# Moving a side product from the first norm joint of a transformer layer to the second

**Trace summary.** One profiled execution on the slowest core, in us unless ns is written; L12 is line 12 of the kernel. 1 busy time (PEld: TensorE's weight loads), 2 busy tenths in 40 slices (PEclk: granted clock), 3 DMA queues, 4 the chain that ended last, 5 costly groups with the idle time before them and its releaser, 6 DMA issues. The chain is left out here.

```text
span 268.9 us, 3643 instructions; the slowest of 8 cores (265.1 to 268.9 us)
## 1 busy us (share of the span) xinstructions
PE 256.2 (95%) x1260; PEld 205.1 (76%) x1260; DVE 214.1 (80%) x273; ACT 187.4 (70%) x283; POOL 37.0 (14%) x45
## 2 busy tenths in 40 slices
PE   7789999999999899999999999999999999999990
PEld 6678897666677688789787768888888888888790
DVE  2099728889999658484789997989898989986974
ACT  5299349778489335264769898888889778774772
POOL 1010059101053000001030033030303000001000
PEclk9999999999999999999999999999999999999998
DMA  6999999896678107576269949999999999997002
GB/s 143 248 328 327 268 319 297 285 220 258 202 261 260 60 2 216 193 240 232 79 217 279 357 135 329 301 333 346 338 343 333 290 333 344 343 325 297 1 1 78
DMA packets 20050, 65.60 MB, mean 244 GB/s; under 512 B 2368, under 2 KB 3264, under 8 KB 20032
## 3 DMA queue, kind: packets, MB, share of 16 engines
q1 hardware_dynamic: 18416, 61.69, 70.7%
q10 hardware_dynamic: 1296, 3.02, 3.8%
q0 software_dynamic: 320, 0.66, 1.1%
HBM read 64.31 MB, written 0.53 MB: 241 GB/s over the span
## 5 line engine op out<-in xcount | busy, mean ns | idle before, releaser
L850 DVE TENSOR_TENSOR low<-raw,high 128x1024 fp32r<-128x1024 f32 (+2 forms) x110 | 132.3, 1231 | 20.9 <-ACT high L595 20.8
L595 ACT ACTIVATE high<-raw 128x1024 fp32r<-128x1024 f32 (+2 forms) x110 | 112.6, 1048 | 28.5 <-PE ps L1143 21.8
L1139 PE MATMUL ps<-high,hh 128*128 128x512 f32 (+2 forms) x116 | 48.4, 417 | 3.2 <-DVE hl L875 2.3
L1141 PE MATMUL ps<-low,hh 128*128 128x512 f32 (+2 forms) x116 | 43.1, 371 | 0.0
L1143 PE MATMUL ps<-high,hl 128*128 128x512 f32 (+2 forms) x116 | 42.9, 370 | 0.0
L1139 PEld LDWEIGHTS ps<-high,hh 128*128 128x128 f32 x116 | 21.9, 189 | 10.6 <-DVE low L850 3.9
L1139 PE MATMUL ps<-high,u_high 128*128 128x512 f32 x64 | 25.6, 401 | 0.0
L1143 PE MATMUL ps<-high,u_low 128*128 128x512 f32 x64 | 25.2, 394 | 0.0
L1141 PEld LDWEIGHTS ps<-low,hh 128*128 128x128 f32 x116 | 22.0, 190 | 4.2 <-issue 1.4
L1141 PE MATMUL ps<-low,u_high 128*128 128x512 f32 x64 | 25.1, 393 | 0.0
L1143 PEld LDWEIGHTS ps<-high,hl 128*128 128x128 f32 x116 | 21.9, 189 | 4.0
(11 more groups left out here) (220 smaller groups left out, 411.2 us busy)
## 6 DMA issues: line engine op xcount, KB each, us to landing
raw<-in_w_stream SPq DMA_DIRECT2D x105, 512.0 KB, 9.2
xt<-in_x_t SPq DMA_DIRECT2D x7, 256.0 KB, 11.2
gains<-in_gain_rows ACTq DMA_DIRECT2D x3, 512.0 KB, 7.3
raw<-in_w_stream SPq DMA_DIRECT2D x3, 416.0 KB, 11.1
w_q<-in_w_uq SPq DMA_DIRECT2D x1, 768.0 KB, 14.5
raw<-in_w_stream SPq DMA_DIRECT2D x2, 256.0 KB, 7.0
lb<-lb_kept POOLq DMA_DIRECT2D x1, 512.0 KB, 10.7
w_kv<-in_w_ukv SPq DMA_DIRECT2D x1, 512.0 KB, 15.8
```

What stands on the lines that cost most here:

```text
L595: act.activation(high[n % PAIRS][:, cols], raw[slot][:, cols], ACT.Copy).then_inc(high_made, 1)
L850: dve.tensor_tensor(low[n % PAIRS][:, cols], raw[raw_slot(n)[0]][:, cols], high[n % PAIRS][:, cols].bitcast(F32), ALU.subtract).then_inc(l ...
L1139: pe.matmul(out, act_high, w_high[:, cols], start=start, stop=False)
L1141: pe.matmul(out, act_high, w_low[:, cols], start=False, stop=False)
```

**Starting point.**

- time, median of 3 runs: 269.71 us (269.56 to 270.61)
- time of the profiled execution: 270.92 us
- its span on the slowest core: 268.9 us
- TensorE matmul busy: 256.2 us (95%)
- VectorE busy: 214.1 us (80%)
- ScalarE busy: 187.4 us (70%)
- GpSimd busy: 37.0 us (14%)
- moved by DMA: 65.60 MB, mean 244 GB/s

**Reference program.**

```python
mix = jnp.concatenate([a, r], axis=-1) @ w_o[i]      # a: attention, r: recurrent heads
x = x + rmsnorm(mix, norm_mix_post[i])               # first joint: x1
h = rmsnorm(x, norm_mlp_pre[i])
m = jnp.square(jax.nn.relu(h @ w_up[i])) @ w_down[i]
x = x + rmsnorm(m, norm_mlp_post[i])                 # second joint: x2
e = p[i] @ w_ple[i]                                  # the side product; p is an input
gate = jax.nn.sigmoid(x @ w_ple_gate[i])
x = x + rmsnorm(e * gate, norm_ple[i])
```

**Modification.**

- The two `ple` tiles leave the place between `wo` and `up`. They are loaded and split within the down stage, ahead of down tiles 10 and 24, into buffers of their own; the other tiles alone rotate through the four pairs.
- The side product runs behind the last down product, where the 12 dummies were. Its copies out of PSUM (ScalarE) come behind the split of x2. Where it was, TensorE gets 8 dummies (`mix_fill`).
- Up and gate products wait for the high parts of the activations first, and for the low parts ahead of the pass that reads them.
- The second joint's sum of two halves (with eps) moves from GpSimd to VectorE; the third up tile and the third gate tile are split earlier in their joints.
- In the middle, `decay.2` and `p_copy.1` change places with their neighbours, and the split of p (`p_high`, `p_low`) moves to the up stage.

```diff
-REST_FILL = 12
+MIX_FILL = 8
-KINDS = ["lat", "f", "g", "h", "q", "hg", "v", "wo", "ple", "up", "down", "gate"]
+KINDS = ["lat", "f", "g", "h", "q", "hg", "v", "wo", "up", "down", "ple", "gate"]
+PLE_AHEAD_OF = {10: 0, 24: 1}
...
+for j in range(COUNT["down"]):
+    TILES += [("ple", PLE_AHEAD_OF[j])] if j in PLE_AHEAD_OF else []
+    TILES.append(("down", j))
+TILES += [("gate", j) for j in range(COUNT["gate"])]
...
-    use.wo3 a_low.2 high.wo6 use.wo4 low.wo6 high.wo7 use.wo5 low.wo7 high.ple0 mix_sq.0 use.wo6
-    low.ple0 mix_gain.0 high.ple1 use.wo7 low.ple1 high.up0 low.up0
+    use.wo3 a_low.2 high.wo6 use.wo4 low.wo6 high.wo7 use.wo5 low.wo7 high.up0 mix_sq.0 use.wo6 low.up0 mix_gain.0
+    high.up1 use.wo7 low.up1
...
     up = FIRST["up"]
-    s += [("use", FIRST["ple"], None), ("mix_sq", 1), ("mix_root",), ("use", FIRST["ple"] + 1, None),
-          ("high", up + 1), ("ple_copy", 0)]
-    s += [("mix_gain", 1)] + [("x1", i) for i in range(PIECES)]
+    s += [("mix_sq", 1), ("mix_root",), ("mix_fill",), ("high", up + 2), ("mix_gain", 1)] + [("x1", i) for i in range(PIECES)]
     s += [("x1_turn", i) for i in range(PIECES)]
-    s += [("x1_high", 0), ("x1_high", 1), ("x1_low", 0), ("low", up + 1), ("x1_low", 1), ("high", up + 2), ("low", up + 2)]
+    s += [("x1_high", 0), ("x1_high", 1), ("x1_low", 0), ("low", up + 2), ("x1_low", 1)]
     s += [("x1_high", 2), ("x1_high", 3), ("x1_low", 2), ("x1_low", 3)]
...
-                s += [("ple_copy", 1), ("x1_sq",), ("x1_root",)]
+                s += [("x1_sq",), ("x1_root",)]
+            if (g, k) == (2, 0):
+                s += [("p_high",), ("p_low",)]
...
-    s += [("mlp_sq", 1), ("mlp_gain", 1), ("mlp_root",), ("rest_fill",)]
+    s += [("use", TILES.index(("ple", j)), None) for j in range(2)]
+    s += [("mlp_sq", 1), ("mlp_root",), ("mlp_gain", 1), ("high", FIRST["gate"] + 2)]
     s += [("x2", i) for i in range(PIECES)]
     for i in range(PIECES):
         s += [("x2_turn", i), ("x2_high", i), ("x2_low", i)]
-    split(FIRST["gate"] + 2)
+        if i == 2:
+            s += [("low", FIRST["gate"] + 2)]
+    s += [("ple_copy", 0), ("ple_copy", 1)]
...
                 elif kind == "mlp_root":
-                    root_of_parts(mlp_squared, 2, 2, 2)
+                    pool.wait_ge(mlp_eps, 1)
+                    pool.tensor_tensor(small["rstd_n"][:, 1:2], small["ssq_n"][:, 2:3], minus_half[:, 0:1],
+                                       ALU.pow).then_inc(n_rstd, 1)
...
                 for out, cols in outs:
                     pe.matmul(out, act_high, w_low[:, cols], start=False, stop=False)
+                if lows is not None:
+                    pe.wait_ge(*lows)
                 for out, cols in outs:
                     last = pe.matmul(out, act_low, w_high[:, cols], start=False, stop=stop)
...
-                    pe.wait_ge(b_low_made, k + 1)
-                    if g == 1:
-                        pe.wait_ge(e_copied, 2)
+                    if g == 0:
+                        pe.wait_ge(b_high_made, k + 1)
```

More of the change, by code:

```diff
@@ L54 @@
 STREAM_AT = {k: sum(COUNT[j] for j in STREAM_KINDS[:n]) for n, k in enumerate(STREAM_KINDS)}
-KINDS = ["lat", "f", "g", "h", "q", "hg", "v", "wo", "ple", "up", "down", "gate"]
-TILES = [(k, j) for j in range(KD // 2) for k in ("lat", "f")] + [(k, j) for k in KINDS[2:] for j in range(COUNT[k])]
+KINDS = ["lat", "f", "g", "h", "q", "hg", "v", "wo", "up", "down", "ple", "gate"]
+PLE_AHEAD_OF = {10: 0, 24: 1}
+TILES = [(k, j) for j in range(KD // 2) for k in ("lat", "f")]
+TILES += [(k, j) for k in ("g", "h", "q", "hg", "v", "wo", "up") for j in range(COUNT[k])]
+for j in range(COUNT["down"]):
+    TILES += [("ple", PLE_AHEAD_OF[j])] if j in PLE_AHEAD_OF else []
+    TILES.append(("down", j))
+TILES += [("gate", j) for j in range(COUNT["gate"])]
 NT = len(TILES)
@@ L86, in raw_slot, with uses_until, pair_of, uses_before_pair @@
     return slot, max((m for m in range(n) if slot_of(m) == slot), default=None)
+IN_PAIRS = [n for n in range(NT) if TILES[n][0] != "ple"]
+USE_ORDER = [n for n in IN_PAIRS if TILES[n][0] != "gate"] + [TILES.index(("ple", j)) for j in range(2)]
+USE_ORDER += [n for n in IN_PAIRS if TILES[n][0] == "gate"]
+def uses_until(n):
+    return USE_ORDER.index(n) + 1
+def pair_of(n):
+    return IN_PAIRS.index(n) % PAIRS
+def uses_before_pair(n):
+    i = IN_PAIRS.index(n)
+    return uses_until(IN_PAIRS[i - PAIRS]) if i >= PAIRS else 0
 RAW_USES = [sum(raw_slot(m)[0] == raw_slot(n)[0] for m in range(n + 1)) for n in range(NT)]
@@ L139 @@
     low.q0 use.h3 proj_act.3 proj_dve.3 high.q1 proj.4 q_rot high.q2 proj_act.4 proj.5 proj_dve.4 sig.3 use.q0
-    low.q1 proj_act.5 high.q3 proj_dve.5 proj.6 use.q1 decay.2 proj_act.6 high.hg0 proj.7 low.q2 proj.8 proj_act.7
+    low.q1 proj_act.5 high.q3 proj_dve.5 proj.6 use.q1 proj_act.6 high.hg0 proj.7 low.q2 decay.2 proj.8 proj_act.7
     decay.4 high.hg1 use.q2 proj_dve.8 proj.9 high.hg2 low.q3 proj.10 proj_dve.9 use.q3 low.hg0 proj.11 q_sig
@@ L144 @@
     ln.2 ln.1 value.1.1 low.v2 ln.3 value.1.2 max.0 exp.0 value.1.3 low.v3 max.1 exp.1 hg_mul value.1.4 log.2
[L145 to L158, removed]
@@ L159 @@
-    low.ple0 mix_gain.0 high.ple1 use.wo7 low.ple1 high.up0 low.up0
+    value.1.5 value.1.6 value.1.7 p_turn.0 log.1 p_copy.0 first.0 value.2.0 p_turn.1 p_copy.1 first.1 value_read.1
+    mix_keys.1 value.2.1 pv.0 score.2 k_sum max.2 exp.2 value.2.2 pv.1 score.3 level.0 max.3 exp.3 grow_keys.0
+    mix_keys.2 value.2.3 p_turn.2 level.1 pick.0 p_copy.2 value.2.4 p_turn.3 grow.0 p_copy.3 value.2.5 log.3 pv.2
+    score.4 max.4 exp.4 late_loads grow_keys.1 mix_keys.3 value.2.6 pv.3 score.5 level.2 pick.1 max.5 exp.5 grow.1
@@ new lines @@
+    value.2.7 job.3 value_read.2 job_exp.3 p_turn.4 p_copy.4 own_load value.3.0 p_turn.5 p_copy.5 kd.3 grow_keys.2
+    mix_keys.4 level.3 pick.2 job.4 job_exp.4 grow.2 value.3.1 pv.4 score.6 max.6 exp.6 kd.4 value.3.2 pv.5
+    score.7 max.7 exp.7 grow_keys.3 mix_keys.5 level.4 pick.3 job.5 job_exp.5 grow.3 value.3.3 p_turn.6 p_copy.6
+    kd.5 value.3.4 p_turn.7 p_copy.7 grow_keys.4 mix_keys.6 level.5 pick.4 value.3.5 grow.4 pv.6 value.3.6 pv.7
+    grow_keys.5 mix_keys.7 level.6 pick.5 value.3.7 grow.5 att_mul att_sq att_root value_read.3 value.0.0 level.7
@@ new lines @@
+    att_scale value.0.1 state.0 high.wo0 pick.6 value.0.2 state.1 low.wo0 grow.6 s_copy a_turn.0 value.0.3
+    high.wo1 s_add a_high.0 low.wo1 a_low.0 pick.7 value.0.4 value.0.5 high.wo2 low.wo2 value.0.6 value.0.7
+    value_read.0 high.wo3 use.wo0 low.wo3 o.0 o.1 high.wo4 low.wo4 o_sq.0 o_root.0 use.wo1 o_sq.1 o_root.1
+    high.wo5 o_gate.0 o_gate.1 use.wo2 o_scale.0 o_scale.1 a_turn.1 a_turn.2 low.wo5 a_high.1 a_low.1 a_high.2
+    use.wo3 a_low.2 high.wo6 use.wo4 low.wo6 high.wo7 use.wo5 low.wo7 high.up0 mix_sq.0 use.wo6 low.up0 mix_gain.0
@@ L170, in use @@
     def use(kind, j, ahead=True):
-        n = FIRST[kind] + j
-        if ahead and n + AHEAD < NT:
-            split(n + AHEAD)
+        n = TILES.index((kind, j))
+        i = IN_PAIRS.index(n) + AHEAD
+        if ahead and i < len(IN_PAIRS):
+            if TILES[IN_PAIRS[i] - 1][0] == "ple":
+                split(IN_PAIRS[i] - 1)
+            split(IN_PAIRS[i])
         s.append(("use", n, None))
@@ L370, in trunk_kernel @@
         e_gated = at("e_gated", [P, D], f_at + 20480)
-        p_raw = at("p_raw", [P, 2, P], f_at)
-        p_high = at("p_high", [P, 2, P], f_at + 1024, F32R)
-        p_low = at("p_low", [P, 2, P], f_at + 2048, F32R)
+        p_raw = at("p_raw", [P, 2, P], f_at + 26624)
+        p_high = at("p_high", [P, 2, P], f_at + 27648, F32R)
+        p_low = at("p_low", [P, 2, P], f_at + 28672, F32R)
+        ple_high = [at(f"ple_high{j}", [P, WIDTH], offset, F32R) for j, offset in enumerate((e0_at + 12288, l_at + 4096))]
+        ple_low = [at(f"ple_low{j}", [P, WIDTH], offset, F32R) for j, offset in enumerate((l_at + 12288, f_at + 16384))]
         scaled = at("scaled", [P, D], l_at)
@@ L409, in trunk_kernel @@
                                      "q_sig", "q"))
-        mix_eps = sem("mix_eps")
+        mix_eps, mlp_eps = sem("mix_eps"), sem("mlp_eps")
         (job_full, job_act, kd_made, v_full, v_act, v_dve, k_sum_made, blocks_made, g_made, keys_made, keys_mixed, level_full, picked, state_full,
@@ L434, in tile_width, with parts_of @@
             return 2 * (LAT + Q_LORA) if kind == "lat" else WIDTH
+        def parts_of(n):
+            kind, j = TILES[n]
+            return (ple_high[j], ple_low[j]) if kind == "ple" else (high[pair_of(n)], low[pair_of(n)])
         def in_pairs(l, first, second, base=0, count=BANK):
@@ L508, in root @@
                 pool.tensor_tensor(out, mean, minus_half[:, 0:out.shape[1]], ALU.pow).then_inc(done, 1)
[L510 to L520, removed]
             pool.memset(minus_half[:, :], -0.5).then_inc(filled, 1)
@@ L573, in pool_program @@
                 elif kind == "mlp_root":
-                    root_of_parts(mlp_squared, 2, 2, 2)
```

(58 more changed lines are left out.)

**Effect.** The edit saved 0.88% of the run time.

Over six runs each, the changed kernel takes 267.16 us (266.66 to 269.90) and the kernel before 269.43 us (269.21 to 270.61): a ratio of 0.9912, 95% interval 0.9882 to 0.9941, that is a gain of 1.6 to 3.2 us. The profiled execution after took 268.53 us, with a span of 266.5 us. The time is set by the slowest of eight cores, and cores differ by some us in the first 40 us, where inputs arrive. From the first softmax row on, the stretches of the eight cores agree to a few hundredths (the last one to 0.11 us), so the change is read there. The table gives differences of the start times of ScalarE instructions on one core, as the median of the eight cores of the two profiled executions. An eviction is a copy of a product out of PSUM; a turn, further down, is a transposition on TensorE.

A forecast was written before the change was run, and what follows sets the result against it. TensorE was taken to bound the kernel from the output projection to the gate, with time to win only at the two norm joints. Terms 0.4 + 0.9 + 0.2 = 1.5 us of 269.7 gave 268.2 us, range 267.2 to 269.5.

The forecast's parts named there:

- First joint: Joint between output projection and up stage: with one split fewer in VectorE's queue, x1 comes about 0.4 us earlier.
- Early up stage: Up stage behind x1: TensorE's two waits for low parts, 0.35 and 0.94 us, nearly go, about 0.9 us won.
- Down stage: Down stage: two more low parts, 2.4 us of VectorE's work, are worked off between tiles; no wait expected.
- The feared 1.2 us for each: Down stage, strongest way to the other side: each added split stops TensorE for its whole 1.2 us; no separate chance.
- the 0.6 us for the side product's copies: Gate, strongest way to the other side: ScalarE's copies delay the third tile by 0.6 us; no separate chance.
- The reordered middle: about zero: Middle of the kernel: its reordered steps change the time by about zero.
- Gate waits on high parts first: nearly nothing, since low parts did not hold it: Start of the gate: awaiting high parts first gains nearly nothing, as low parts did not hold it.
- The sum on VectorE, 0.2 us: Second joint: moving the sum from GpSimd to VectorE brings x2 about 0.2 us earlier.

**Why the prediction missed, and what it had right.**

The time fell by 2.3 us, from 269.43 to 267.16, where 1.5 us were forecast; the median lies 0.04 us below the range of 267.2 to 269.5. On every core, from the first softmax row to the end, 2.95 us were gained. The main cause is three kinds of wait of TensorE that the change shortens: for VectorE's queue in the first joint and the early up stage, from which two weight splits are gone (1.56 us); for a copy on ScalarE in the middle that no longer stands behind a waiting step (1.08 us); and for the low parts ahead of the gate (0.42 us).

- **First joint, right.** The forecast was that the side product's own length cost nothing, but one low part ahead of the sum of squares delayed x1 by 0.4 us. Measured 0.42 us. With two subtractions of a low part's size put back on VectorE alone, all of it was lost again; with the middle's order, the waits for high parts and the second joint's sum as in the change, but the side product left in its old place, nothing of it was gained.
- **Early up stage, right for the move, but not the whole.** Nearly all of TensorE's two waits for low parts, 0.9 of 1.29 us, was to go. They fell to 0.23 us, and the way from the first high part of x1 to the second relu from 25.66 to 24.52 us, 1.14 us. With the changed kernel's up and gate products waiting for low parts first again, 0.95 us of that stayed; the other 0.19 us came from the high parts first, for which the forecast had no term in this stage. With the two subtractions put back, or the side product in its old place, it took 25.66 and 25.65 us, as before.
- **Down stage, nearly right.** No wait was forecast for the two added splits; there was one of 0.21 us, and the stretch grew by 0.12 us. The feared 1.2 us for each did not come, nor the 0.6 us for the side product's copies ahead of the gate's third tile: TensorE has no wait in the gate behind its first load. The side product in place of the dummies changed nothing, as forecast (24.36 us to the first high part of x2, before 24.35).
- **"The reordered middle: about zero", wrong; this is the step that failed.** It gave 1.08 us, more than a third of the whole. The diff moved one copy on ScalarE ahead of a key mixing; the mixing waits for VectorE, and TensorE's second attention product needed the copy, for which its weight loads waited 1.24 us. With this copy moved alone in the kernel before, the stretch from the first softmax row to the square of the attention row fell from 39.63 to 38.55 us, as with the whole change. The forecast gave no reason for its zero, and the trace of before had the wait on show.
- **"Gate waits on high parts first: nearly nothing, since low parts did not hold it", wrong.** Before, the gate's first weight load came only when the first low part of x2 was done. With low parts awaited first again in the changed kernel, the way from the first high part of x2 to the gate's first eviction took 9.31 us instead of 8.91, 0.40 us more.
- **The sum on VectorE, 0.2 us: right for x2, but not by itself for the time.** x2 started 0.19 us earlier after the read-out of the square. With low parts first, that left just 0.02 us of gain (9.31 us beside 9.33): the turn of x2's first piece is held by the product ahead of it on TensorE, and the first low part follows that turn. With high parts first the gate's load follows the last turn, which waits for the last piece of x2. So about 0.2 of the gate's 0.42 us hang on the earlier x2 and 0.2 on the high parts first; this split is an estimate from the rows of both kernels, as high parts first with the late x2 was not run.

The forecast's 0.4 + 0.9 + 0.2 = 1.5 us thus lacked 1.08 us of the middle, about 0.2 us of the gate and 0.2 us of the early up stage, and 0.12 us was given back in the down stage. That the time of the slowest core came out near the range is partly luck: from the first softmax row on, the forecast had 1.5 of the 2.95 us.

The 2.3 us of the timed medians and the 2.95 us of the stretches do not contradict each other: the interval reaches from 1.6 to 3.2 us. In the two profiled executions the difference is the head, the part ahead of the first softmax row: the slowest core reached that row at 85.12 us before and at 85.70 after, 0.58 us later, and the spans differ by 2.4 us. In the execution after, the slowest core came to the first eviction of the latent projection at 41.15 us, the fastest at 36.76 us; behind that point they differ by 0.01 us (225.35 and 225.34).

**What to carry to other kernels.**

On an engine that works its queue in order, look for a step that waits and for what stands behind it: a copy that is ready waits as long as the step ahead of it. Here ScalarE's wait of 2.48 us cost TensorE 1.24. Filler for one engine is not free when it must be prepared by another: where that other engine's queue is what holds things up, as VectorE's was here, price a moved product by the splits it brings, not by its matmuls. When a diff reorders a stretch, read that stretch's waits before writing zero, and when a wait row says "issue", ask which semaphore the instruction takes first.

**What was not expected of the hardware.**

The head of a run differs between cores by more than the whole change (36.76 to 41.15 us to the first eviction of the latent projection in one execution). Windows of the slowest core of the changed kernel (core 4; stretch, length, busy us of PE, PEld, DVE, ACT, POOL, granted clock, DMA share, GB/s):

```profile
8.00:12.00 4.00, 3.08 (x17) 2.31 (x15) 0.28 (x1) 0.74 (x2) 0.00 (x0) 1.00 0.78 250
12.00:16.00 4.00, 2.33 (x13) 2.14 (x14) 3.35 (x9) 3.58 (x7) 0.58 (x1) 0.89 1.02 346
16.00:20.00 4.00, 4.00 (x16) 3.28 (x15) 4.00 (x7) 4.00 (x7) 0.18 (x1) 0.68 0.94 304
```

TensorE was idle for some 2.6 us between 8 and 16 us, and its mean granted clock fell to 0.89 and then 0.68 (a part of the time at 1.2 instead of 2.4 GHz). The slowest core of the profiled execution before was idle 2.3 us at 12 to 16 us and kept 1.00. A late slowest core can hide some tenths of a microsecond of a change, as the 0.58 us above, and the timed ratios of two partial kernels showed less gain than their stretches: 0.9985 with the middle's copy moved alone, where 1.05 us of the stretches would give 0.996, and 0.9981 with all but the move of the side product, where 1.50 us would give 0.994. That the head is the cause in these timed runs is not shown. The median span of a core did follow: 266.8 us before, 265.9 and 265.2 with the parts, and 263.6 with all of the change (the last from another series of runs).

One thing stays open. In the kernel with all but the move, 8 of 80 records of a core had a mean clock below 0.990; in the runs of the kernel before beside it, none of 152. In its profiled execution the core with the lowest clock (0.988) was at 0.91 and 0.67 in the stretches from 8 to 12 and from 12 to 16 us, and at 1.00 in all that follows. So there too the clock was lost in the head; what ties it to the rest of the kernel was not tried.
